# Entry of the recurrence layer: four latent positions turned and projected ahead of the context's

**Profiler page.** How to read it: one execution, slowest core, us unless ns; L and a number is a source line. 1 busy time by engine, 2 the same in 40 slices (tenths; PEclk the granted TensorE clock), 3 DMA queues, 4 the chain that set the end, 5 groups by cost and what they waited for, 6 DMA issues and landing times.

```text
span 2550.0 us, 34782 instructions
## 1 busy us (share of the span) xinstructions
PE 2505.7 (98%) x13215; PEld 2059.8 (81%) x13215; DVE 1648.3 (65%) x2404; ACT 1125.4 (44%) x1923; POOL 0.2 (0%) x4
## 2 busy tenths in 40 slices
PE   6999999999999999999999999999999999999998
PEld 2578788888887888888888888878888887987887
DVE  2368789788997546464545557567566757657664
ACT  3422122222225635353534446456455646555563
POOL 0000000000000000000000000000000000000000
PEclk8999999999999999999999999999999999999999
DMA  9975376656675523333332425665544465644463
GB/s 372 375 272 171 119 214 190 201 168 214 229 247 165 151 81 103 94 99 99 94 104 82 115 83 180 203 221 176 176 154 157 162 238 183 189 159 154 165 212 134
DMA packets 380893, 440.34 MB, mean 173 GB/s; under 512 B 23086, under 2 KB 254312, under 8 KB 378856
## 3 DMA queue, kind: packets, MB, share of 16 engines
q1 hardware_dynamic: 372544, 414.24, 50.3%
q10 hardware_dynamic: 8232, 24.52, 2.6%
HBM read 430.29 MB, written 8.41 MB: 172 GB/s over the span
## 4 chain that ended last, share of the span: by engine, by line
PE 94%; DVE 2%; DMA 2%; ACT 1%; issue 1%; ACTq 0%; DVEq 0%; SPq 0%
PE ps L1280 15%; PE ps L1281 15%; PE ps L1282 15%; PE ps L1283 13%; PE ps L1285 13%; PE ps L1284 13%; PE ps L1304 1%; DMA raw<-in_ada_w_dram 1%; PE ps L1957 1%; PE ps L1965 1%; PE ps L1660 1%; PE ps L1652 1%; PE ps L1689 1%; PE ps L1664 1%; PE ps L1418 1%
## 5 line engine op out<-in xcount | busy, mean ns | idle before, releaser
L2058 DVE TENSOR_TENSOR wl<-raw,wh 128x1024 fp32r<-128x1024 f32 (+1 forms) x586 | 693.6, 1206 | 316.9 <-ACT wh L665 308.7
L665 ACT ACTIVATE wh<-raw 128x1024 fp32r<-128x1024 f32 (+1 forms) x586 | 596.6, 1043 | 624.4 <-PE ps L1285 237.7
L1280 PE MATMUL ps<-hTh,wh 128*128 128x512 f32 (+1 forms) x1820 | 681.4, 374 | 3.4 <-DVE wl L2058 1.9
L1281 PE MATMUL ps<-hTl,wh 128*128 128x512 f32 (+1 forms) x1820 | 673.8, 370 | 0.0
L1282 PE MATMUL ps<-hTh,wl 128*128 128x512 f32 (+1 forms) x1820 | 672.1, 369 | 0.0
L1283 PE MATMUL ps<-wh,hTh 128*128 128x512 f32 (+2 forms) x1568 | 614.9, 392 | 2.3 <-DVE hTl L2778 2.3
L1285 PE MATMUL ps<-wh,hTl 128*128 128x512 f32 (+2 forms) x1568 | 604.7, 386 | 0.0
L1284 PE MATMUL ps<-wl,hTh 128*128 128x512 f32 (+2 forms) x1568 | 603.7, 385 | 0.0
L1280 PEld LDWEIGHTS ps<-hTh,wh 128*128 128x128 f32 x1820 | 342.8, 188 | 71.6 <-issue 7.5
L1282 PEld LDWEIGHTS ps<-hTh,wl 128*128 128x128 f32 x1820 | 342.2, 188 | 60.0
L1281 PEld LDWEIGHTS ps<-hTl,wh 128*128 128x128 f32 x1820 | 343.0, 188 | 58.7 <-issue 1.0
(11 more groups left out here) (310 smaller groups left out, 1869.9 us busy)
## 6 DMA issues: line engine op xcount, KB each, us to landing
raw<-in_ada_w_dram SPq DMA_DIRECT2D x96, 1024.0 KB, 5.9
raw<-in_w_in_dram SPq DMA_DIRECT2D x88, 1024.0 KB, 5.2
raw<-in_od_w_in_dram SPq DMA_DIRECT2D x256, 256.0 KB, 3.8
raw<-in_ev_w_in_dram SPq DMA_DIRECT2D x192, 256.0 KB, 4.3
raw<-in_w_out_dram SPq DMA_DIRECT2D x32, 1024.0 KB, 5.1
raw<-in_ev_w_out_dram SPq DMA_DIRECT2D x16, 1024.0 KB, 5.1
raw<-in_od_w_in_dram SPq DMA_DIRECT2D x16, 1024.0 KB, 5.0
raw<-in_od_w_out_dram SPq DMA_DIRECT2D x16, 1024.0 KB, 5.1
```

The lines of the kernel that those rows point to most:

```text
L665: nc.scalar.activation(wh[:, ch.spl, part], raw[:, ch.raw, part], ACT.Copy).then_inc(s_hi, 1)
L1280: nc.tensor.matmul(out, w_h, x_h, start=first, stop=False, skip_group_check=True)
L1281: nc.tensor.matmul(out, w_h, x_l, start=False, stop=False, skip_group_check=True)
L2058: nc.vector.tensor_tensor(wl[:, ch.spl, part], raw[:, ch.raw, part], wh[:, ch.spl, part].bitcast(F32), ALU.subtract).then_inc(s_lo, 1)
```

**Timings so far.**

| | kernel before |
|---|---|
| median of 3 runs | 2552.0 us |
| profiled execution, its own time | 2551.78 us |
| its span in the profile | 2550.0 us |
| PE (TensorE matmul) busy | 2505.7 us, 98% |
| PEld (TensorE weight load) busy | 2059.8 us, 81% |
| DVE (VectorE) busy | 1648.3 us, 65% |
| ACT (ScalarE) busy | 1125.4 us, 44% |
| mean granted TensorE clock, share of full | 0.995 |

**Task.**

```python
# first layer's end, latent rows (x) and context rows (ctx), 256 x 2048 each
x   = x   + gate   * rms_norm(y,  post_g[0])
ctx = ctx + gate_c * rms_norm(yc, post_g[0])
# second layer's entry
h  = rms_norm(x,   pre_g[1]) * (1.0 + scale)   + shift
hc = rms_norm(ctx, pre_g[1]) * (1.0 + scale_c) + shift_c
# hgrn2_mixer, for each of 16 heads of 128
zf_l, zb_l, i_l, q_l, g_l = split(h @ w_in)
zf_c, zb_c, i_c           = split(hc @ w_in[:, :3 * 2048])
```

**Change tried.** The order of the units becomes all four early latent ones, then the four context ones, then pairs. The first four latent units use free halves of two load buffers as scratch. TensorE projects the latent half of positions 0 to 3 (before: 0 and 1), then the context half of each, then positions 4 to 7 whole. The high and low splits of the weight halves are moved in among the last tiles. The loads of the next two weight chunks wait for one more unit and for the last squares, since these use the same buffers.

```diff
@@ -481,15 +481,15 @@
         s_xq, s_xn = sem("x_root_ready"), sem("x_scaled")
         s_gl, s_ld = sem("post_norm_arrived"), sem("layer_done")
 
-        UNITS = [(0, 0), (0, 1), (0, 2), (1, 0), (1, 1), (1, 2)] + [(v, i) for i in range(3, 8) for v in range(2)]
+        UNITS = [(v, i) for v in range(2) for i in range(4)] + [(v, i) for i in range(4, 8) for v in range(2)]
 
         def unit_bank(n):
-            return ps[:, 4 + n % 4, :].rearrange("p (k m) -> p k m", k=2)
+            return ps[:, 4 + (n if n < 3 else (n - 3) % 4), :].rearrange("p (k m) -> p k m", k=2)
 
         def unit_rows(n):
-            if n < 3:
-                return raw[:, 2 + n % 2, 0:BLK].rearrange("p (a x) -> p a x", a=2)
-            return area(S0 + (n - 3) % 4 * TOK, 2, SEQ)
+            if n < 4:
+                return raw[:, 2 + n % 2, n // 2 * BLK:(n // 2 + 1) * BLK].rearrange("p (a x) -> p a x", a=2)
+            return area(S0 + (n - 4) % 4 * TOK, 2, SEQ)
 
         def unit_low(v, i):
             return KT + UNITS.index((v, i)) + 1
@@ -605,7 +605,8 @@
                 sp.dma_start(x_save[t * P:(t + 1) * P, :], X4[:, t, :]).then_inc(s_save, 16)
                 for u in (2 * t + 4, 2 * t + 5):
                     load_residual(u)
-            sp.wait_ge(s_plo, KT + 3)
+            sp.wait_ge(s_plo, KT + 4)
+            sp.wait_ge(s_xq, 4)
             for c in range(2, 4):
                 load_head(0, c)
             with sp.Fori(1, HEADS) as h:
@@ -867,9 +868,7 @@
 
                 v, i = UNITS[n]
                 act.wait_ge(s_pt, KT + n + 1)
-                if n == 2:
-                    act.wait_ge(s_plo, KT + 1)
-                if n >= 7:
+                if n >= 8:
                     act.wait_ge(s_plo, KT + n - 3)
                 for k in range(2):
                     ins = nc.scalar.activation(unit_rows(n)[:, k, :], unit_bank(n)[:, k, :], ACT.Identity,
@@ -897,22 +896,22 @@
             hi_head(0, 0)
             act.wait_ge(s_l1m, 1)
             unit(0)
+            hi_head(0, 1)
             unit(1)
             act.wait_ge(s_used, out0(15).piece(1))
             last_square(3, 4, SQ0, 0)
-            hi_head(0, 1)
+            unit(2)
+            hi_head(0, 2)
             x_square(2)
+            unit(3)
             x_square(3)
-            for n in (2, 3, 4, 5):
+            hi_head(0, 3)
+            for n in range(4, 8):
                 unit(n)
-            hi_head(0, 2)
-            for n in (6, 7):
-                unit(n)
-            for c in range(3, 8):
-                hi_head(0, c)
-                if c < 7:
-                    unit(2 * c + 2)
-                    unit(2 * c + 3)
+            for p in range(4, 8):
+                hi_head(0, p)
+                unit(2 * p)
+                unit(2 * p + 1)
 
             def keep(h):
                 act.wait_ge(s_o, h * 2)
@@ -1565,8 +1564,10 @@
 
                 v, i = UNITS[n]
                 pe.wait_ge(s_xn, 4 * v + (3 if i < 2 else 4))
-                if n >= 4:
+                if n >= 7:
                     pe.wait_ge(s_ph, KT + n - 3)
+                elif 3 <= n < 6:
+                    pe.wait_ge(s_ph, KT + n - 2)
                 elif n == 2:
                     pe.wait_ge(s_xa, 6)
                 for k in range(2):
@@ -1613,15 +1614,16 @@
                     ins.then_inc(s_used, 1)
 
             pe.wait_ge(s_qT, 6)
-            for c in range(2):
-                first_project(c, 0)
-            unit_turn(3)
+            for p in range(4):
+                first_project(p, 0)
+                if p == 0:
+                    unit_turn(3)
             unit_turn(4)
             unit_turn(5)
-            first_project(0, 1)
-            unit_turn(6)
-            first_project(1, 1)
-            unit_turn(7)
+            for p in range(4):
+                first_project(p, 1)
+                unit_turn(6 + 2 * p)
+                unit_turn(7 + 2 * p)
 
             def head_proj(h, p):
 
@@ -1703,12 +1705,12 @@
                 if fin:
                     head_sum(h - 1)
 
-            for c in range(2, 8):
-                first_project(c)
-                if c < 6:
-                    unit_turn(2 * c + 4)
-                    unit_turn(2 * c + 5)
-                elif c == 6:
+            for p in range(4, 8):
+                first_project(p)
+                if p == 4:
+                    unit_turn(14)
+                    unit_turn(15)
+                if p == 6:
                     pe.wait_ge(s_ph, 2 * KT)
                     gate_rows(1)
             pe.wait_ge(s_posf, 1)
@@ -2564,28 +2566,27 @@
             finish_tile(2, 4, X4, GB0, 13, late, XB0, 0)
             lo_head(0, 0)
             low_unit(0)
+            lo_head(0, 1)
             low_unit(1)
             dve.wait_ge(s_used, out0(15).piece(1))
             finish_tile(3, 4, X4, GB0, 13, late, XB0, 0)
-            lo_head(0, 1)
+            low_unit(2)
+            lo_head(0, 2)
             x_root(2)
             x_scale(2, 0)
+            low_unit(3)
             x_scale(2, 1)
             x_root(3)
             x_scale(3, 0)
-            low_unit(2)
             x_scale(3, 1)
-            for n in (3, 4, 5):
+            lo_head(0, 3)
+            for n in range(4, 8):
                 low_unit(n)
-            lo_head(0, 2)
-            for n in (6, 7):
-                low_unit(n)
-            for c in range(3, 8):
-                lo_head(0, c)
-                if c < 7:
-                    low_unit(2 * c + 2)
-                    low_unit(2 * c + 3)
-                if c == 3:
+            for p in range(4, 8):
+                lo_head(0, p)
+                low_unit(2 * p)
+                low_unit(2 * p + 1)
+                if p == 5:
                     dve.wait_ge(s_qT, 6)
                     gate_scale(1)
             dve.wait_ge(s_plo, 2 * KT)
```

**After the run.** New time over old: 1.0024, so close to no change.

The changed kernel takes 2558.86 us, the median of 16 runs (2556.81 to 2560.72), against 2552.18 us of the kernel before (16 runs, 2551.70 to 2553.55). By the medians it is 6.7 us slower; the ratio is 1.0024, 95% interval 1.0017 to 1.0030, so it is slower clear of noise, but whether by more than 0.2% is not settled. The profiled execution took 2558.74 us, with a span of 2557.0 us.

A forecast was written before the change was run, and what follows sets the result against it. TensorE was taken to bound the kernel. Waits and split positions summed to 4.3 us more, some 3.7 us followed instruction by instruction; with 3.8 us for a lower clock it predicted 2559.5 us, range 2554.5 to 2563.0.

The forecast's parts named there:

- The old waits: At the entry, TensorE's waits of 1.9 us (a weight half's low split) and 1.4 us (scaled context rows) go: at most 3.3 us won.
- ScalarE's chain: Two more units and a high split, 4.1 us, precede the squares' end; TensorE waits 4.6 us for the fourth weight half.
- A second wait of 2.1 us: Before the context half starts, context turns, a unit and its low part must pass: another 2.1 us.
- More matmuls: Two more positions projected in split halves cost TensorE 0.6 us.
- The clock: The new gap can lower TensorE's clock, as near the kernel's start; counted at 3.8 us as the likelier case.
- The sum: At the entry, 0.3 + 4.6 + 2.1 + 0.6 - 3.3 = 4.3 us more; followed instruction by instruction, some 3.7 us.
- The other side: If the fourth half's splits came in time, both old waits vanish for 0.6 us of split positions: 2549.3 us, faster.

**Why the prediction was right.**

The change projects the latent half of four positions ahead of the context's; a position is one of the eight steps in which TensorE projects head 0, each with its own half of a weight chunk. It made the kernel slower, 2552.18 to 2558.86 us, mainly because the weight half of the fourth position is split into its high and low part only after the squares of both context tiles on ScalarE and the context scaling on VectorE. TensorE waits 4.39 us for it, and the clock falls behind that wait for another 1.5 us. With these two splits alone moved ahead of the squares, the kernel took 2553.04 us, ratio 1.0000 to the kernel before (0.9991 to 1.0009), with every added matmul still in it; in the traces 5.23 us of the 6.68 us went with them.

- **The old waits go.** The prediction took off 3.3 us for a wait for a low split and one for scaled context rows. Both are gone from the trace (1.89 and 1.42 us). Right.
- **ScalarE's chain grows by two units (a unit scales and rounds two turned blocks) and a high split, so the fourth half comes late.** Predicted: squares end at 825.3 us, the half is ready at 828.2, a wait of 4.6 us. Measured: 825.6, TensorE starts at 828.51, 4.39 us. Right. It could be read off because ScalarE had no idle time there: 4.11 us of work were put ahead of the end of the squares, and it moved from 821.24 to 825.59, by 4.35 us, of which 0.24 us are a later start of the whole stage.
- **A second wait of 2.1 us ahead of the context halves.** Measured 2.07 us. Right. Its cause is TensorE's own order, turns directly ahead of the product that needs them: with the first two context turns put ahead of the fourth latent half it vanished, and the kernel took 2553.65 us.
- **More matmuls.** 0.6 us for two more positions in halves; 2.98 + 2.24 against 4.92 us each, so 0.6. The 3.8 us by which TensorE is busy longer are mostly not these: 2.8 us of them are matmuls at half clock.
- **The clock.** That it would fall was right; the size and form were off: 3.8 us behind the long wait, against 2.8 us measured, in two falls of 1.4 to 1.5 us, one behind each wait. No line gave the 3.8 us: the one fall that the prediction points to, near the start of the kernel, lasted more than 20 us. That the size came within 1 us is in part luck. With the long wait filled by matmuls that do nothing else, only the first fall went and the stage was 1.50 us shorter. The Trainium skill ("TensorE: Matmul & The Clock Gate", Part 1: The HAM clock gate) says that the gate itself was seen at two rates only, half and full. The trace agrees: where the granted clock is 0.50 it has 0.213 us from start to start for 256 columns, which is 1.2 GHz, against 0.119 us where it is 1.00.
- **The sum.** Predicted 3.7 + 3.8 = 7.5 us, measured 6.7 us by the medians; in the traces the stage grew by 6.68 us: waits 3.3, clock 2.8, split positions 0.6. The terms that the prediction lists for waits and positions add up to 4.3 us; it went on with 3.7, whose working is not given. Measured are 3.9.
- **The other side**, 2549.3 us with both old waits gone at no price, was worked out for the case that the fourth half comes in time, and it left out the second wait of 2.1 us that the prediction had itself counted. With the splits moved ahead, the time was still only that of the kernel before: in the trace a wait of 2.06 us for the context stays, with a fall of the clock behind it.

What stays open: five of the 16 runs took 2556.81 to 2557.28 us at a mean granted clock of 0.994 to 0.995, the others 2558.60 to 2560.72 us at 0.993. Shorter stretches at half clock in the five would explain it; only one execution has a trace, so it is argued, not shown. The same page and section of the Trainium skill say that the number of slow matmuls at the start of a kernel varies between runs of that kernel; no run here shows it matmul by matmul. The splits moved ahead and the context turns moved ahead were not run together, so what the new order is worth with both waits gone is open.

**What to carry to other kernels.**

When an operand is asked for earlier, move its whole chain of preparation on the other engines as far ahead, too; here all but one of four splits were moved enough, and that one cost more than the reordering could win. Add up the in-order list of the engine that is already full: it gave the new wait to 0.2 us before anything ran. A wait of a few microseconds on TensorE can be charged with the slow matmuls behind it as well, here about 1.5 us each time, and these appear in the profile as busy time.

**What was not expected of the hardware.**

A wait of 2.06 us was followed by half clock, in the kernel with the splits moved (0.87, then 0.50) and in that with the gap filled (0.56 and 0.58), whereas the waits of 1.89 and 1.42 us in the profiled execution of the kernel before left it at 1.00. The length of the wait alone does not decide it. Near its start the kernel before waited 2.13 us, up to 16.25 us, and the clock stayed at 1.00 up to 22 us. Counted from the first turn behind one row of projection matmuls to the first projection matmul behind the turns, 3.09 us passed in each of the two kernels in which the clock fell, and 3.13 us in the kernel before (822.13 to 825.26 us), where it did not.

The place of the fall differs, too. Behind the 4.39 us wait the first six matmuls or so still ran at the full clock's distance (828.51 to 829.33 us), and behind the 2.06 us wait of the kernel with the splits moved it was still at full rate until about 831.5 us, 1 us after the restart. But behind the second wait of the changed kernel and of that with the gap filled the first distance was already slow (0.34 and 0.37 us, against 0.23 us behind the first), and with the context turns moved ahead the clock fell in the pause itself (0.50 from 827.5 to 828.0 us). What decides this, no run here shows.
